# A decoder layer whose token mixer runs inside the expert gathers: PSUM banks divided anew in the first two tiles

## The chip, the cores and the metric

The kernel runs on one core of one Trainium2 chip. The core has five engines with a queue each: PE (TensorE, matrix products into PSUM), DVE (VectorE), ACT (ScalarE), POOL (GpSimd) and SP (SyncE, which here only issues transfers); 16 DMA engines move data between HBM and SBUF. Each engine works through its queue in order, and semaphores tie the queues together. PSUM, which PE writes and ACT and DVE read, has eight banks of 128 x 512 float32. The metric is the device time of one execution in microseconds, as a median over runs. Instructions that only wait or branch are not counted as busy.

## What is computed

One layer over 1024 tokens of width 1024. A token mixer of two head groups (gated linear attention, GLA, and retention) reads the normalised rows through one input projection and writes back through one output projection; both groups carry a state from chunk to chunk. Then every token picks 8 x 16 of 16384 experts by product keys, and each expert is one row `u` (a dot product with the token) and one row `v` (added to the result).

```python
def token_mixers(xn, w_in, ..., w_out):
    gq, gk, gv, gg, ga, rq, rk, rv, rg = split(xn @ w_in)
    o_gla = head_rmsnorm(gla_chunked(q, k, v, log_a)) * silu(gg)
    o_ret = head_layernorm(retention_chunked(q, k, v)) * silu(rg)
    return concatenate([o_gla, o_ret]) @ w_out

def peer(xt, w_q, subkeys, u, v):            # a block of tokens
    q = (xt @ w_q).reshape(t, 8, 2, 128)
    s = einsum('thcd,hcnd->thcn', q, subkeys)
    s_top, i_top = top_k(s, 16)              # per head and side
    cand = s_top[:, :, 0, :, None] + s_top[:, :, 1, None, :]
    best, pos = top_k(cand.reshape(t, 8, 256), 16)
    g = softmax(best)
    act = gelu(einsum('td,thkd->thk', xt, u[idx]))
    return einsum('thk,thkd->td', g * act, v[idx])

h = h + token_mixers(rmsnorm(h)); h = h + peer(rmsnorm(h)); h = rmsnorm(h)
```

## The kernel before

**Tiles and slots.** The tokens are eight tiles of 128 (a ninth, the meta tokens, only feeds the states). The expert part of tile t is 128 slots, one for each of 8 x 16 picks. For slot n POOL issues a gather of 128 rows `u|v`, 8 KB each, 1 MB in all (`gather`, L430); DVE multiplies and sums (L1364); ACT takes the Gelu and lays the coefficient on a diagonal (L996, L998, L1002); PE adds the weighted `v` rows into banks 6 and 7 (L764). The rows lie in a ring of eight buffers, and a gather waits until PE has read the buffer's last rows.

**What runs beside the slots.** While tile t is in its slots, the routing of tile t+1 has to be finished: its mixed rows are transposed, projected by `w_out` (`project_out`, L674), normed, transposed, projected to 16 queries (`query`, L693) and scored against the keys (`scores`, L712), and DVE searches the scores (`route`, L1236, four parts). The call `ahead` (PE L726, ACT L977) puts each piece at the slot that an `Ahead` table names. From tile 2 on `w_out`, `w_q` and the keys stay in SBUF (`STEADY`). During tiles 0 and 1 there is no room for them, since the mixer's weights lie there: they are streamed, 26 chunks of 512 KB through three buffers (`load_chunk`, L305).

**The mixer.** Its two groups are generators of steps on PE, ACT and DVE: `gla` has 16 steps for a tile (`GLA_STEPS`), `ret` 13. The meta tile and tiles 1 and 2 (numbered from 1) run ahead of all slots in the order `HEAD_ORDER` writes out, with the first routing in the middle as one block: tiles 0 and 1 of the mixer, the routing, then tile 2 while DVE searches. The other six tiles run inside slots: all their GLA steps in tile 0 (`WITH_GLA`), all their retention steps in tile 1 (`WITH_RET`). The normalised rows that retention needs a tile later go out to HBM (`keep_rows`) and come back (`load_rows`).

**Banks.** GLA uses banks 0 to 5 (`two_banks`, `att_ps`, `gates_ps`, `xT_ps`), retention banks 0, 1, 4 and 5 in tile 1, and the streamed routing banks 0 to 5 too. So the mixer stops while a routing streams:

```python
PAUSED = dict(mix=18, out=range(21, 29), ..., query=range(39, 55),
              score=range(56, 60), search=range(60, 118), ...)
GLA_SLOTS = {**spread(GLA_STEPS, range(0, 16)), **spread(GLA_STEPS * 5, range(60, 127))}
RET_SLOTS = {**spread(RET_STEPS, range(0, 13)), **spread(RET_STEPS * 5, range(60, 122))}
```

One mixer tile runs in slots 0 to 15, the routing pieces in slots 18 to 59, one chunk a slot, and five mixer tiles from slot 60 on. SP issues all these transfers in one hand-written order, each behind the waits of those ahead of it.

Of the kernel before, what the change touches and what calls it, by code (L numbers as in the profile page):

```python
# [11 lines left out]
P = 128  # L12
# [31 lines left out]
GLA_STEPS, RET_STEPS = 16, 13  # L44
HEAD_ORDER = "gggrrggggrrggg" "rrr" "ggrgrgrgrgrr"

# [26 lines left out]


def spread(steps, slots):
# [5 lines left out]
               score=range(45, 77, 8), search=range(52, 110), exp=106, publish=111)  # L81
PAUSED = dict(mix=18, out=range(21, 29), residual=(30, 31), root=32, norm=35, rows=36, query=range(39, 55),
              score=range(56, 60), search=range(60, 118), exp=115, publish=120, streamed=True)
GLA_SLOTS = {**spread(GLA_STEPS, range(0, 16)), **spread(GLA_STEPS * 5, range(60, 127))}
RET_SLOTS = {**spread(RET_STEPS, range(0, 13)), **spread(RET_STEPS * 5, range(60, 122))}
WITH_GLA = Ahead(mixing=GLA_SLOTS, **PAUSED)
WITH_RET = Ahead(mixing=RET_SLOTS, **PAUSED)

ADD_AT, FINAL_ROOT_AT, FINAL_NORM_AT = 0, 3, 6
HEAD_SEARCH, HEAD_PUBLISH = 3, 21  # L90
# [16 lines left out]

def chunk_read(T, c):

    if c == KC - 1:  # L110
        return "out_ps", 2 * T + 2
    n = c - KC
    if n >= 0 and n % 4 == 3:
        return "q_ps", 4 * T + n // 4 + 1
    before = c if c < KC else KC - 1 + n - n // 4
    return "used", (KC - 1 + HC - HC // 4) * T + before + 1
# [23 lines left out]
def layout(nc):  # L140
# [28 lines left out]
    for name, shape in (("xT", [P, KC, P]), ("xrow", [P, 2, D]), ("xn", [P, D]), ("gaT", [RANK + 1, P]),  # L169
# [4 lines left out]
                        ("mix_g", [P, M_GEND]), ("stat", [P, 4])):  # L174
        m[name] = g.put(name, shape)
# [19 lines left out]
    zone = Memory(nc, scratch)  # L195
    m["late"] = ret("_p", Memory(nc, base), [(zone, "ropeA rqk kz rT rqx att v gate o cen sq hstat mix hg rope")])
    m["late"]["xT"] = zone.put("xT_p", [P, 2, KC, P])
# [6 lines left out]
def program(nc, block, io, out, m, bank, mixed, rows_T, sem):  # L204
# [20 lines left out]
    att_ps = [bank[4], bank[5]]  # L225
# [6 lines left out]
    def two_banks(t):  # L232
        return bank[6:8] if t <= EARLY else bank[0:2]
# [20 lines left out]
    def scores_kept(g):  # L254
        return stream[:, 2 if g < 2 else 0, BANK * (g % 2):BANK * (g % 2 + 1)]
# [6 lines left out]
    def _(sp):  # L262
# [10 lines left out]
        def load_ret_constants(r, t0, t1):  # L273
            sp.dma_start(r["rope"][:], io["rope"][:, t0:t1, :]).then_inc(sem["ret_in"], 16)
# [16 lines left out]
        def load_rows(t):  # L291
            if t > EARLY + 2:
                sp.wait_ge(sem["rg_ps"], t - 2)
            sp.wait_ge(sem["xT_out"], 16 * (TILES - EARLY))
# [10 lines left out]
        def load_chunk(T, c):  # L305
            if c >= CHUNK_BUFS:
                name, count = chunk_read(T, c - CHUNK_BUFS)
                sp.wait_ge(sem[name], count)
            elif T:
                sp.wait_ge(sem["route"], ROUTE_STEPS * PARTS * T)  # L310
            if c < KC:
                source = io["w_out"][0, P * c:P * (c + 1), :]
            elif c < KC + HC:
                source = io["peer_w_q"][c - KC]
            else:
                source = io["subkeys_T"][:, D * (c - KC - HC):D * (c - KC - HC + 1)]
# [40 lines left out]

        sp.wait_ge(sem["cur"], 1)
# [7 lines left out]
        for t in range(EARLY + 1, TILES + 1):  # L366
            if t + 3 <= TILES:
                load_x(t + 3)
            if t < TILES:
                keep_rows(t + 1)  # L370
            store_gla(t)
            if t == EARLY + 1:
                for c in range(CHUNK_BUFS, CHUNKS):
                    load_chunk(1, c)

        sp.wait_ge(sem["gg_ps"], TILES)
        load_weights("wrqk", late, "w_late")
        load_weights("wrv wrg", late, "w_late")
        sp.wait_ge(sem["mixed_g_out"], 16 * TILES)
        load_rows(EARLY + 1)  # L380
        load_ret_constants(late, EARLY + 1, TILES + 1)
        load_rows(EARLY + 2)
# [5 lines left out]
        sp.wait_ge(sem["cur"], 2)  # L388
        for t in range(EARLY + 1, TILES + 1):
# [1134 lines left out]
```

## Time and profile before

| what | value |
|---|---|
| median of 3 runs | 3289.18 us (3287.64 to 3292.38) |
| the profiled execution, its own time | 3291.87 us |
| its span, first to last instruction | 3290.1 us |
| PE, PEld, DVE, ACT, POOL busy | 73%, 28%, 58%, 37%, 37% of the span |
| mean granted TensorE clock | 0.82 |
| bytes moved | 1180.59 MB, 359 GB/s over the span |
| of these, the gathers of expert rows | 1073.81 MB |

PEld is PE's loading of weights, which overlaps its products. The granted clock is the share of 2.4 GHz that TensorE was given, on average; it has two levels, 2.4 and 1.2 GHz. DMA share is the mean busy share of the 16 engines. The chain of waits is the work that ended last, followed back from the end: at each step to what released it. Its shares by engine are DMA 43%, PE 27%, DVE 11%, issue 8%, ACT 7%.

### The profile page before, as it was taken

The page shows a single profiled execution, that of the slowest core. Times are in us where ns is not written, and L with a number is a line of the kernel's source. Part 1 is how long each engine was busy: PE and PEld are TensorE (multiplying, and loading weights), DVE is VectorE, ACT ScalarE, POOL GpSimd, SP SyncE. Part 2 cuts the span into 40 slices and gives each one's busy share as a digit, 9 for nine tenths or more (in the row PEclk, how much of TensorE's full clock was granted, in tenths as well). Part 3 has the DMA queues.
Part 4 walks back from the last instruction along what each step waited for, and adds up shares of the span by engine and source line. Part 5 has one row for each costly group of instructions (what it writes and reads, how often), then busy time and mean ns, then how long its engine had stood idle before and what let it go on. Part 6 is the DMA issues. An engine that isn't in the chain of part 4 may idle for free.

```text
span 3290.1 us, 42134 instructions
## 1 busy us (share of the span) xinstructions
PE 2394.4 (73%) x12702; PEld 906.5 (28%) x12702; DVE 1916.4 (58%) x4600; ACT 1221.2 (37%) x3583; POOL 1229.8 (37%) x1092
## 2 busy tenths in 40 slices
PE   8686778886878876477677667876686668666666
PEld 4453243332234322132114211421142114111111
DVE  1255545664444766358756875686568656865454
ACT  3123435654432334243334333333433343333333
POOL 0001332221332223245544554455345534455554
PEclk9896998988889898697779777977797689766766
DMA  5225997777899778999999999999999999999997
GB/s 225 87 80 224 348 424 297 258 249 292 317 424 358 255 258 302 386 422 426 426 420 426 426 414 411 426 425 410 404 426 426 410 403 426 426 413 422 427 427 328
DMA packets 174258, 1180.59 MB, mean 359 GB/s; under 512 B 19089, under 2 KB 20258, under 8 KB 41650
## 3 DMA queue, kind: packets, MB, share of 16 engines
q0 software_dynamic: 147456, 1073.81, 80.2%
q1 hardware_dynamic: 26546, 103.74, 8.1%
q8 instruction: 115, 1.88, 0.2%
q14 instruction: 141, 1.16, 0.1%
HBM read 1165.94 MB, written 11.53 MB: 358 GB/s over the span
## 4 chain that ended last, share of the span: by engine, by line
DMA 43%; PE 27%; DVE 11%; issue 8%; ACT 7%; POOL 2%; SPq 2%; POOLq 0%; DVEq 0%; ACTq 0%
DMA rows<-in_peer_uv,idx_cur 36%; PE bank L764 10%; PE bank L458 9%; DVE rows L1364 4%; PE bank L683 3%; DMA stream<-in_peer_w_q 3%; POOL rows L438 2%; PE bank L706 2%; ACT diag L1002 2%; DMA stream<-in_w_out 1%; ACT coef L998 1%; DMA xn_next<-mixed_dram 1%; ACT acts L996 1%; ACT L996 1%; SPq L403 1%
## 5 line engine op out<-in xcount | busy, mean ns | idle before, releaser
L764 PE MATMUL bank<-rows,diag 64*64 64x512 f32 x8192 | 1412.5, 774 | 722.2 <-ACT diag L1002 690.1
L438 POOL DMA_INDIRECT rows<-in_peer_uv,idx_cur x1024 | 1206.0, 1178 | 1740.0 <-PE bank L764 1474.3
L1364 DVE SCALAR_TENSOR_TENSOR rows<-rows,xn_cur 128x1024 f32<-128x1024 f32 x1024 | 1248.6, 1222 | 825.3 <-DMA rows<-in_peer_uv,idx_cur 823.8
L996 ACT ACTIVATE acts<-dots 128x1 f32<-128x1 f32 x1024 | 208.2, 203 | 1495.5 <-DVE rows L1364 1466.8
L764 PEld LDWEIGHTS bank<-rows,diag 64*64 64x64 f32 x8192 | 280.1, 156 | 1675.8 <-issue 1659.8
L1002 ACT ACTIVATE diag<-cst,coef 128x64 f32<-128x64 f32 x1024 | 358.3, 350 | 95.4 <-ACT coef L998 1.1
L998 ACT ACTIVATE coef<-acts,g_cur 128x1 f32<-128x1 f32 x1024 | 303.9, 297 | 33.4
L706 PEld LDWEIGHTS bank<-xT_b,w_q 128*128 128x128 f32 x1280 | 151.8, 195 | 67.1 <-issue 59.8
L706 PE MATMUL bank<-xT_b,w_q 128*128 128x128 f32 x1280 | 167.1, 285 | 0.0
L427 POOL COPY idx_cur<-idx_next 128x16 uint32<-128x16 uint32 x64 | 23.6, 369 | 293.1 <-DVE idx_next L1331 272.0
L706 PE MATMUL bank<-xT_b,stream 128*128 128x128 f32 x768 | 100.1, 287 | 22.1 <-DMA stream<-in_peer_w_q 21.3
L706 PEld LDWEIGHTS bank<-xT_b,stream 128*128 128x128 f32 x768 | 92.7, 198 | 52.8 <-DMA stream<-in_peer_w_q 39.2
L683 PE MATMUL bank<-w_out,xT_b 128*128 128x512 f32 x160 | 85.7, 661 | 0.0
L1364 DVE DVE_READ_ACCUMULATOR rows<-rows,xn_cur 128x1 f32 x1024 | 83.7, 82 | 0.0
L996 ACT ACT_TABLE_LOAD x62 | 79.5, 1283 | 6.1 <-DVE rows L1364 5.1
L458 PE MATMUL bank<-wgv,xT 128*128 128x512 f32 x144 | 68.9, 626 | 2.6 <-DMA wgv<-in_wgv 2.6
L458 PE MATMUL bank<-wrqk_p,xT_p 128*128 128x512 f32 x96 | 55.1, 727 | 21.0 <-DMA xT_p<-rows_T_dram 18.7
L463 PE MATMUL bank<-cst,xn_next 128*128 128x128 f32 x128 | 22.9, 337 | 63.0 <-DMA xn_next<-mixed_dram 59.1
L458 PE MATMUL bank<-wgqk,xT 128*128 128x512 f32 (+1 forms) x144 | 64.4, 595 | 0.0
L458 PE MATMUL bank<-wgg,xT 128*128 128x512 f32 x128 | 58.2, 601 | 0.0
L683 PE MATMUL bank<-stream,xT_b 128*128 128x512 f32 x96 | 49.3, 643 | 12.2 <-DMA stream<-in_w_out 11.4
L1314 DVE TENSOR_TENSOR hot<-hot,topf 128x256 f32<-128x256 f32 x128 | 48.7, 422 | 6.7
(210 smaller groups left out, 1769.9 us busy)
## 6 DMA issues: line engine op xcount, KB each, us to landing
stream<-in_peer_w_q SPq DMA_DIRECT2D x48, 512.0 KB, 9.0
rows<-in_peer_uv,idx_cur POOLq DMA_INDIRECT x1024, 14.7
stream<-in_w_out SPq DMA_DIRECT2D x24, 512.0 KB, 9.8
w_q<-in_peer_w_q SPq DMA_DIRECT2D x3, 2560.0 KB, 54.6
xrow<-in_x SPq DMA_DIRECT2D x8, 512.0 KB, 3.6
h_ring<-in_x SPq DMA_DIRECT2D x8, 512.0 KB, 7.9
xn_next<-mixed_dram SPq DMA_DIRECT2D x8, 512.0 KB, 8.8
out_dram<-h_ring SPq DMA_DIRECT2D x8, 512.0 KB, 9.2
```

Of the source, the lines that this page charges most:

```text
L403: sp.dma_start(w_q[:, 5 * g:5 * g + 5], io["peer_w_q"].rearrange("n p (k c) -> p n k c", c=P)[:, 5 * g:5 * g + 5])\
L427: pool.tensor_copy(idx_cur[:, cols], idx_next[:, cols]).then_inc(sem["staged"], 1)
L438: pool.indirect_dma_start(out=rows[:, n % RR, :], out_offset=None, in_=io["peer_uv"], in_offset=bass.IndirectOffsetOnAxis(ap=idx_cur[:, n: ...
L458: last = mm(ps[:, skip:BANK], src[:, k, :], w[:, k, skip:BANK], start=(k == 0), stop=(k == KC - 1))
L683: last = mm(q_ps[half][:], xT_b[:, k, :], w[:, BANK * half:BANK * (half + 1)], start=(k == 0), stop=(k == KC - 1))
L706: last = mm(q_ps[g % 2][:, P * (n % 4):P * (n % 4 + 1)], w[:, k, :], xT_b[:, k, :], start=(k == 0), stop=(k == KC - 1))
L764: product = mm(o_ps[r][HALF * i:HALF * (i + 1), :], diag[toks, n % DR, :], rows[toks, n % RR, D + BANK * i:D + BANK * (i + 1)], start=(n = ...
L996: A(acts[:, one], dots[:, one], ACT.Gelu).then_inc(sem["gelu"], 1)
L998: A(coef[:, one], acts[:, one], ACT.Copy, scale=g_cur[:, one]).then_inc(sem["coef"], 1)
L1002: A(diag[:, n % DR, :], fold, ACT.Copy, scale=coef[:, one]).then_inc(sem["diag"], 1)
L1314: last = V.tensor_tensor(hh, hh, f4[:, h, c, :].unsqueeze(1).to_broadcast([P, TOPK, TOPK]), ALU.mult)
L1364: V.scalar_tensor_tensor(rows[:, n % RR, 0:D], rows[:, n % RR, 0:D], 1.0, xn_cur[:], ALU.mult, ALU.mult, accum_out=dots[:, n:n + 1]).then_ ...
```

## The change

Banks 0 to 3 now belong to the mixer and banks 4 and 5 to the streamed routing, in the first routing and in tiles 0 and 1. GLA's attention moves from banks 4 and 5 into banks 2 and 3, which the gates and the next tile's transposed rows use too; retention's attention moves into the halves of its own two banks, and its tiles alternate between banks 0, 1 and banks 2, 3. The waits follow the banks: GLA's attention scores now wait for the copy of the next tile's rows, its first product for the last tile's outputs, and queries 8 to 15 for the copied scores of the two groups ahead. The copied scores lie in `cand` instead of in the chunk buffers.

With that the tables are new. Mixer steps are spread evenly over nearly all slots, and the 26 chunks stand in every second slot beside them. SP's order is derived from the same tables, and the weights for tiles 2 to 7 (`w_out`, `w_q`, the keys) are issued when retention's last step is done, slot 113 instead of 121. The key chunks are streamed in the middle and at the end of the queries, instead of both at the end. Ahead of the slots, the third mixer tile (tile 2) and the first routing run interleaved in `LAST_ORDER`, q being a routing step.

```diff
+ROUTE_PE_STEPS = 30
 HEAD_ORDER = "gggrrggggrrggg" "rrr" "ggrgrgrgrgrr"
+LAST_ORDER = "gggrrggg" "qqqqqqqqq" "grr" "qqq" "qqqqqqqq" "q" "qqqqqqqq" "q" "ggrrgrggrgrgrgrgrr"
...
-GLA_SLOTS = {**spread(GLA_STEPS, range(0, 16)), **spread(GLA_STEPS * 5, range(60, 127))}
-RET_SLOTS = {**spread(RET_STEPS, range(0, 13)), **spread(RET_STEPS * 5, range(60, 122))}
...
+WITH_GLA = Ahead(mix=4, out=range(6, 22, 2), residual=(23, 24), root=25, norm=27, rows=28,
+                 query=[*range(31, 47, 2), *range(49, 65, 2)], score=(47, 48, 65, 66), search=spread(57, range(49, 112)),
+                 exp=110, publish=114, streamed=True, mixing=spread(GLA_STEPS * 6, range(0, 126)))
+WITH_RET = Ahead(mix=18, out=range(20, 36, 2), residual=(37, 38), root=39, norm=41, rows=42,
+                 query=[*range(45, 61, 2), *range(63, 79, 2)], score=(61, 62, 79, 80), search=spread(57, range(63, 118)),
+                 exp=117, publish=121, streamed=True,
+                 mixing={**spread(RET_STEPS, range(0, 13)), **spread(RET_STEPS * 5, range(13, 114))})
...
-    att_ps = [bank[4], bank[5]]
+    att_ps = [bank[2], bank[3]]
...
     def two_banks(t):
-        return bank[6:8] if t <= EARLY else bank[0:2]
+        if t <= EARLY:
+            return bank[6:8]
+        return bank[0:2] if t % 2 else bank[2:4]
+
+    def out_ps(streamed):
+        return bank[4:6] if streamed else q_ps
...
     def scores_kept(g):
-        return stream[:, 2 if g < 2 else 0, BANK * (g % 2):BANK * (g % 2 + 1)]
+        return cand[:, BANK * g:BANK * (g + 1)]
...
+                if k == 9 and t == TILES:
+                    sp.wait_ge(sem["gg_ps"], TILES)
+                    load_weights("wrqk", late, "w_late")
+                    load_rows(EARLY + 1)
+                    load_ret_constants(late, EARLY + 1, TILES + 1)
+                    load_weights("wrv wrg", late, "w_late")
+                    load_rows(EARLY + 2)
...
+            elif t > 1:
+                pe.wait_ge(sem["o_g"], 2 * (t - 1))
...
-                pe.wait_ge(sem["o_g"], 2 * (t - 1))
-                if t <= EARLY:
-                    pe.wait_ge(sem["o_r"], 2 * (t - 1))
+                if t < TILES:
+                    pe.wait_ge(sem["xT"], 2 * (t + 2))
...
-            if t > 1:
-                pe.wait_ge(sem["gate_r"], t - 1)
...
+            if t == EARLY + 1:
+                pe.wait_ge(sem["S_new"], TILES + 1)
+            elif t == EARLY + 2:
+                pe.wait_ge(sem["o_g"], 2 * TILES)
+            elif not meta:
+                pe.wait_ge(sem["R_new"], t if t <= EARLY else t - 1)
...
             if n % 4 == 0 and g >= 2:
-                pe.wait_ge(sem["qT"], 4 * T + g - 1)
+                pe.wait_ge(sem["sc" if streamed else "qT"], 4 * T + g - 1)
```

**PE, ahead of the slots.** The piece of PE's order around the first routing; `xn_next` and `stream` are the routing's operands, `wga`, `wgqk`, `wgv`, `wrv_h` and `log_a` the third mixer tile's. Before:

```order
L463 MATMUL bank<-cst,xn_next 128x128 x8
L683 MATMUL bank<-stream,xT_b 128x512 x16
L463 MATMUL bank<-cst,xn_next 128x128 x8
L706 MATMUL bank<-xT_b,stream 128x128 x128
L723 MATMUL bank<-stream,cand 128x128 x16
L478 MATMUL bank<-xT,wga 16x128 x8
L458 MATMUL bank<-wgqk,xT 128x512 x8
L458 MATMUL bank<-wrqk_h,xT 128x512 x8
L496 MATMUL bank<-w2b,gaT 128x256
```

With the change, from the gate product of that tile on:

```order
L552 MATMUL bank<-w2b,gaT 128x256
L516 MATMUL bank<-wgv,xT 128x512 x8
L521 MATMUL bank<-cst,xn_next 128x128 x8
L733 MATMUL bank<-stream,xT_b 128x512 x16
L565 MATMUL bank<-log_a,mix_g 128x256
L566 MATMUL bank<-log_a,mix_g 128x256
L568 MATMUL bank<-mix_g,log_a 128x2 x2
L516 MATMUL bank<-wrv_h,xT 128x512 x8
L521 MATMUL bank<-cst,xn_next 128x128 x8
L757 MATMUL bank<-xT_b,stream 128x128 x64
L774 MATMUL bank<-stream,cand 128x128 x8
L757 MATMUL bank<-xT_b,stream 128x128 x64
```

The routing no longer stands as one block ahead of tile 2: eight steps of tile 2 stand ahead of it, three inside, and the scores come in two halves.

**PE, tile 0.** The piece of slots 13 to 24 before (`rows,diag` x4 are one slot's four products, `wgv` and `log_a` a mixer tile's operands):

```order
L764 MATMUL bank<-rows,diag 64x512 x20
L463 MATMUL bank<-cst,xn_next 128x128 x8
L764 MATMUL bank<-rows,diag 64x512 x12
L683 MATMUL bank<-stream,xT_b 128x512 x2
L764 MATMUL bank<-rows,diag 64x512 x4
L683 MATMUL bank<-stream,xT_b 128x512 x2
L764 MATMUL bank<-rows,diag 64x512 x4
L683 MATMUL bank<-stream,xT_b 128x512 x2
L764 MATMUL bank<-rows,diag 64x512 x4
L683 MATMUL bank<-stream,xT_b 128x512 x2
```

With the change, slots 4 to 9:

```order
L521 MATMUL bank<-cst,xn_next 128x128 x8
L807 MATMUL bank<-rows,diag 64x512 x4
L552 MATMUL bank<-w2b,gaT 128x256
L807 MATMUL bank<-rows,diag 64x512 x4
L733 MATMUL bank<-stream,xT_b 128x512 x2
L516 MATMUL bank<-wgv,xT 128x512 x4
L807 MATMUL bank<-rows,diag 64x512 x4
L516 MATMUL bank<-wgv,xT 128x512 x4
L807 MATMUL bank<-rows,diag 64x512 x4
L733 MATMUL bank<-stream,xT_b 128x512 x2
L807 MATMUL bank<-rows,diag 64x512 x4
L565 MATMUL bank<-log_a,mix_g 128x256
```

A chunk's two products (`stream`) now stand in every second slot, with a mixer step (`wgv`, `log_a`) in most slots around it, where before one stood alone in each of consecutive slots.

**SP, at the end of tile 0.** `wrqk_p`, `wrv_p`, `wrg_p` are retention's weights for tiles 3 to 8, `xT_p` the rows it reads back, `o_g` a finished GLA tile. Before:

```order
L289 DMA rows_T_dram<-xT 128x1024
L281 DMA mixed_dram<-o_g 128x512 x2
L266 DMA wrqk_p<-in_wrqk 128x4096
L266 DMA wrv_p<-in_wrv 128x4096
L266 DMA wrg_p<-in_wrg 128x4096
L295 DMA xT_p<-rows_T_dram 128x1024
```

With the change:

```order
L329 DMA rows_T_dram<-xT 128x1024
L321 DMA mixed_dram<-o_g 128x512
L304 DMA wrqk_p<-in_wrqk 128x4096
L337 DMA xT_p<-rows_T_dram 128x1024
L314 DMA r_rope_p<-in_rope 128x576
L315 DMA r_mix_p<-in_mix_r 128x774
L317 DMA r_hg_p<-in_ret_norm_gain 128x128
L317 DMA r_hg_p<-in_ret_norm_bias 128x128
L304 DMA wrv_p<-in_wrv 128x4096
L304 DMA wrg_p<-in_wrg 128x4096
L337 DMA xT_p<-rows_T_dram 128x1024
L321 DMA mixed_dram<-o_g 128x512
```

Retention's weights and its first rows now stand ahead of the last store of `o_g`, where before they stood behind it.

## Rows read from the trace of the kernel before

**Rows 1.** Busy time by stretch: length, PE, PEld, DVE, ACT, POOL, PEclk, DMA share, GB/s.

```profile
296.00:375.00 79.00, 61.60 (x295) 24.11 (x296) 36.87 (x70) 43.62 (x103) 23.07 (x23) 0.85 0.83 314
375.00:497.00 122.00, 94.50 (x640) 48.64 (x638) 48.80 (x82) 40.86 (x129) 45.19 (x44) 0.99 1.01 422
497.00:802.00 305.00, 256.67 (x1198) 110.82 (x1198) 175.46 (x491) 166.65 (x352) 72.38 (x72) 0.91 0.73 262
802.00:880.00 78.00, 48.80 (x196) 17.28 (x200) 32.73 (x61) 25.71 (x64) 14.65 (x15) 0.76 0.86 322
880.00:1020.00 140.00, 109.94 (x712) 55.66 (x704) 59.04 (x101) 48.83 (x156) 51.09 (x51) 0.91 1.01 418
1020.00:1298.00 278.00, 225.41 (x932) 82.96 (x936) 181.14 (x495) 100.17 (x258) 69.43 (x68) 0.88 0.74 270
1298.00:1660.00 362.00, 233.31 (x1380) 78.96 (x1372) 221.80 (x534) 123.36 (x406) 159.96 (x141) 0.78 1.00 416
1660.00:1985.00 325.00, 227.61 (x1360) 77.76 (x1360) 220.54 (x533) 123.29 (x405) 154.01 (x136) 0.83 1.01 420
```

**Rows 2.** The copies that open tiles 1 and 2, tile xn_cur.

```profile
L1359 DVE COPY xn_cur<-xn_next x1: 694/694/694, 802.2 to 802.2; 128x1024 f32<-128x1024 f32 x1
...
L1359 DVE COPY xn_cur<-xn_next x1: 695/695/695, 1297.4 to 1297.4; 128x1024 f32<-128x1024 f32 x1
```

**Rows 3.** PE's groups, 375 to 497 us: busy, mean ns, idle before and releaser.

```profile
L706 PE MATMUL bank<-xT_b,stream 128*128 128x128 f32 x256 | 32.8, 281 | 10.0 <-DMA stream<-in_peer_w_q 10.0
```

**Rows 4.** PE's groups, 802 to 880 us, the projection that opens tile 1.

```profile
L458 PE MATMUL bank<-wrqk_p,xT_p 128*128 128x512 f32 x16 | 9.7, 761 | 18.7 <-DMA xT_p<-rows_T_dram 18.7
```

**Rows 5.** PE's groups, 1020 to 1298 us, two projections of equal shape.

```profile
L458 PE MATMUL bank<-wrqk_p,xT_p 128*128 128x512 f32 x80 | 45.5, 720 | 2.2 <-ACT stream L965 2.2
L458 PE MATMUL bank<-wrv_p,xT_p 128*128 128x512 f32 x80 | 37.0, 605 | 0.0
```

**Rows 6.** DMA of tile 0: all packets, and the streamed chunks to landing.

```profile
DMA packets 24724, 156.16 MB, mean 309 GB/s; under 512 B 2736, under 2 KB 2736, under 8 KB 8240
...
stream<-in_peer_w_q SPq DMA_DIRECT2D x16, 512.0 KB, 9.1
```

**Rows 7.** DMA of tile 1: all packets.

```profile
DMA packets 25214, 158.54 MB, mean 320 GB/s; under 512 B 2768, under 2 KB 3024, under 8 KB 8995
```

**Rows 8.** The chain of waits, 100 to 300 us: start, length, what.

```profile
192.55 0.61 ACT stream L965
...
214.20 0.87 DVE top L1248 x4
...
232.41 0.89 DVE top L1248 x4
...
295.63 0.70 DVE xn_cur L1359
```

**Rows 9.** The timeline ahead of the first routing: start, length, what, idle before.

```profile
124.59 1.94 PE L463 MATMUL bank<-cst,xn_next 128*128 128x128 f32 x8 [17.93 <-DMA xn_next<-mixed_dram]
```

**Rows 10.** POOL's timeline: the seventh gather and what it waited for.

```profile
296.47 1.91 POOL L438 DMA_INDIRECT rows<-in_peer_uv,idx_cur  x1 [18.03 <-DVE r_cen_h L1221]
```

**Rows 11.** PE's timeline inside a GLA tile: start, length, what.

```profile
603.87 1.16 PE L550 MATMUL bank<-gqs,gT 64*128 64x64 f32 x16
...
614.09 1.09 PE L764 MATMUL bank<-rows,diag 64*64 64x512 f32 x8
```

**Rows 12.** The chain of waits there: VectorE's copy of the next tile's rows.

```profile
603.01 0.68 DVE xT L1059
```

**Rows 13.** ScalarE's groups, 497 to 802 us: table loads ahead of the Gelu.

```profile
L996 ACT ACT_TABLE_LOAD x25 | 32.1, 1283 | 0.4
```

**Rows 14.** SyncE's queue at the end of tile 1: the weights for tiles 2 to 7.

```profile
1290.93 0.43 SPq L400 DMA_DIRECT2D w_out<-in_w_out  x1
```

**Rows 15.** Longest waits, 1290 to 1400 us: PE at the opening of tile 2.

```profile
PE bank L463 <- DMA xn_next<-mixed_dram: 36.4, 1, 36.4
```

**Rows 16.** What SyncE's queue waited for, 490 to 1300 us: total, times, longest.

```profile
SPq L285 <- DVE r_cen_p L1221: 283.2, 5, 72.3
```

More of the change, by code:

```diff
@@ L72, in __init__, with use_of @@
         self.search, self.streamed, self.mixing = search, streamed, mixing
+    def use_of(self, c):
+        if c < KC:
+            return next(n for n, k in self.out.items() if k == c)
+        if c in (keys_chunk(0), keys_chunk(2)):
+            return next(n for n, g in self.score.items() if g == (1 if c == keys_chunk(0) else 3))
+        return next(n for n, k in self.query.items() if query_chunk(k) == c)
 def spread(steps, slots):
@@ L356, in _, with streaming @@
         store_ret(2)
+        def streaming(T, n, at):
+            for c in range(CHUNK_BUFS, CHUNKS):
+                k = c - CHUNK_BUFS
+                if at.use_of(k) == n:
+                    load_chunk(T, c)
         sp.wait_ge(sem["cur"], 1)
@@ L365, in _ @@
             load_chunk(1, c)
[L366 to L382, printed above, removed]
+        done = 0
+        for n in range(SLOTS):
+            streaming(1, n, WITH_GLA)
+            for _ in range(WITH_GLA.mixing.get(n, 0)):
+                t, k = EARLY + 1 + done // GLA_STEPS, done % GLA_STEPS
+                done += 1
+                if k == 5 and t + 3 <= TILES:
+                    load_x(t + 3)
+                if k == 9 and t == TILES:
[5 more added lines that the diff above has]
+                    load_rows(EARLY + 2)
+                if k == 11 and t < TILES:
+                    keep_rows(t + 1)
+                if k == 15:
+                    store_gla(t)
         for c in range(CHUNK_BUFS):
@@ L387, in _ @@
         load_residual(2)
-        sp.wait_ge(sem["cur"], 2)
-        for t in range(EARLY + 1, TILES + 1):
-            if t > EARLY + 1 and t < TILES:
-                load_rows(t + 1)
-            store_ret(t)
-            if t == EARLY + 1:
-                sp.wait_ge(sem["mixed_r_out"], 16 * t)
-                load_mixed(2)
-                for c in range(CHUNK_BUFS, CHUNKS):
-                    load_chunk(2, c)
+        done = 0
+        for n in range(SLOTS):
+            streaming(2, n, WITH_RET)
+            for _ in range(WITH_RET.mixing.get(n, 0)):
+                t, k = EARLY + 1 + done // RET_STEPS, done % RET_STEPS
+                done += 1
+                if k == 6 and t + 2 <= TILES:
+                    load_rows(t + 2)
+                if k == 12:
+                    store_ret(t)
+                    if t == EARLY + 1:
+                        sp.wait_ge(sem["cur"], 2)
+                        sp.wait_ge(sem["mixed_g_out"], 16 * t)
+                        sp.wait_ge(sem["mixed_r_out"], 16 * t)
+                        load_mixed(2)
         sp.wait_ge(sem["rg_ps"], TILES)
@@ L682, in project_out @@
             for half in range(2):
-                last = mm(q_ps[half][:], xT_b[:, k, :], w[:, BANK * half:BANK * (half + 1)], start=(k == 0), stop=(k == KC - 1))
+                last = mm(out_ps(streamed)[half][:], xT_b[:, k, :], w[:, BANK * half:BANK * (half + 1)], start=(k == 0), stop=(k == KC - 1))
                 if k == KC - 1:
@@ L722, in scores @@
             for n in range(4):
[L723 removed]
+                last = mm(score_ps(g, streamed)[:, P * n:P * (n + 1)], qT[:, 4 * g + n, :], keys[:, n, :], start=True, stop=True)
             last.then_inc(sem["s_ps"], 1)
```

269 lines of the change are left out of this document (143 added, 126 removed).

## The prediction

> **What bounds the kernel now.** Read the busy time by stretch first [rows 1]: its edges are the ends of the kernel's phases. From 1660 us on a tile takes 325 us with the DMA engines full (share 1.01, 420 GB/s), and 136.5 MB go through; the gathers set that pace, and the change leaves it alone. Tile 2 takes 362 us at 416 GB/s, or 150.6 MB: 14.1 MB more than a later tile, the weights that become resident. Tiles 0 and 1, from 295.6 through 802.2 to 1297.4 us [rows 2, 8], take 506.6 and 495.2 us. There two pictures alternate. While a routing streams (375 to 497 and 880 to 1020 us) the DMA engines are full and PE is idle for 27.5 of 122 and 30.1 of 140 us, a good part of it waiting for chunks [rows 3]. While the mixer runs (497 to 802 and 1020 to 1298 us) it is the other way round: PE is busy for 257 of 305 and 225 of 278 us and the DMA share falls to 0.73 and 0.74. Each resource waits while the other works, and the change puts both kinds of work into the same slots.
>
> What could be had at most: in tile 0 PE is busy for 61.6 + 94.5 + 256.7 = 412.8 us, and the 156.16 MB that move [rows 6] need 372 us at 420 GB/s. In tile 1 PE is busy for 384.1 us and 158.54 MB [rows 7] need 377 us. So neither tile can come near the 325 us of a later one: PE's own work is the floor in tile 0, PE and DMA together in tile 1.
>
> **Ahead of the slots: nothing.** Today PE waits 17.9 us for the stored rows before the first routing [rows 9]. The change puts three projections there; sixteen matrix instructions of that kind take 37.0/5 = 7.4 us [rows 5], so 22 us, and the routing begins some 4 us later. Another projection and the decays stand between its output product and its second transposition, some 8 us more. Against that the first half of the scores comes after 8 queries instead of 16, and DVE, which today begins near 192 us [rows 8] and needs 232.4 - 214.2 = 18.2 us for each of four parts, can begin a few us earlier and is interrupted less. The indices should be out some 10 us sooner. But a gather beyond the sixth waits for the end of tile 2's mixing, 18.0 us today [rows 10], and tile 0 opens after DVE's tail of that tile. Seven of 29 mixer steps stand behind the publishing of the indices now, twelve with the change. I take 0, with 10 us either way.
>
> **Tile 0: -49 us.** Four terms.
> - The chunk waits go. A chunk's buffer is refilled when its reader is done and read again six slots later, at some 3.6 us a slot 21 us; a chunk lands in 9.1 us [rows 6]. PE's 27.5 idle us of the streaming stretch [rows 1] go: -27.5.
> - The mixer's own idle time stays in part. In the long stretch 80 steps cost 305 - 256.7 = 48.3 us of idle PE, 0.60 us a step; the first stretch has 17.4 us, of which 16 steps explain 9.6 and the opening 7.8. Of the 96 steps, 46 will stand in slots 6 to 66, where 26 routing pieces of about 2 us (a query is 16 instructions, and 256 of them took 32.8 us [rows 3]) stand ahead of them and fill such waits; there I count half. 50 x 0.6 + 46 x 0.3 + 7.8 = 51.6 us, against 48.3 + 17.4 = 65.7: -14.1.
> - The clock. The granted clock was 0.85 and 0.91 in the two mixing stretches, a mix of 2.4 and 1.2 GHz. At 0.91, 18% of 257 busy us lie at the lower level and would take half as long at the upper one, 23 us, and by the same sum 9 us in the first stretch. PE falls to the lower level after waits that become rarer but don't vanish; I take a third to a half, -12.
> - Retention's three 2 MB weights are loaded in the last ten slots instead of at the end: 6.3 MB beside ten slots' 10.7 MB is 40 us of DMA where PE needs 36: +5.
>
> New waits: the attention scores of GLA wait for the copy of the next tile's rows. In the trace these scores start at 603.87 us [rows 11] and the copy's last half runs from 603.01 to 603.69 [rows 12], so the wait would have been over. At worst it costs both halves, 1.4 us, in six tiles: 8 us. The Trainium skill (PSUM — Partial Sum Buffer, section "PSUM bank collisions raise a hardware error") says that two engines must not touch one bank and quadrant at the same time, so that waits have to be kept by bank and not by address: packing more tenants into fewer banks then costs a wait for each pair. By that rule tile 0 would gain 41 us instead of 49; by the row the wait is met before PE arrives, and I count 0. The spreading could also cost ScalarE table loads. The long stretch has 25 loads ahead of the Gelu, 1.283 us each, in five mixer tiles [rows 13]: five a tile, as many as a tile has steps with another table, so every such step already pays its reload and none is added. The Trainium skill (ScalarE: Activation LUTs, section "Rules for kernel authors") asks to do all of one table set before switching, and puts a load at about 2.7 us; one reload more for each tile would be an estimated 16 us by that page and 8 us by the row.
>
> **Tiles 1 and 2: -67 us.**
> - Tile 1 opens with PE waiting 18.7 us for retention's rows [rows 4], which stand behind the last store. With the change they are issued some eight slots before it: -18.7.
> - The streaming stretch's 30.1 idle us go, as in tile 0.
> - 65 steps cost 52.6 idle us, 0.81 each. Of 78 steps, 40 stand beside routing pieces: 38 x 0.81 + 40 x 0.4 = 47 us, against 52.6 + 10.5 for the 13 opening steps: -16.
> - The clock: wrqk's 80 instructions took 45.5 us and wrv's 37.0, though they are of one shape [rows 5]; 8.5 us in one line. With 0.76 and 0.88 of the clock in the two mixing stretches the same sum as above gives up to 39 us; I take -18.
> - Retention ends in slot 113. The last 14 slots are then paced by their 14.9 MB, 35 us, not by PE, whose part of them is 14 x 1.1 us [rows 11]: +20.
> - The resident weights are issued at 1290.9 us now [rows 14] and some 40 us sooner with the change. Their 14.1 MB cost the same 33.6 us of DMA in tile 1's end as in tile 2; only the rest of tile 2's 37 extra us goes, where PE stood 36.4 us for mixed rows that were queued behind those weights [rows 15]: -4.
>
> The sum is 3291.87 - 49 - 67 = 3176 us for the profiled execution, 1.8 us of it outside the span of 3290.1. The median of the runs lies 2.7 us below that execution, so **3174 us**.
>
> **The rivals.**
> 1. The idle time stays with every step and the clock stays as it is; only the chunk waits and the late rows go. Then tile 0 gains 27.5 - 5 and tiles 1 and 2 gain 18.7 + 30.1 - 20 + 4, in all 55: 3234 us. For it: in the mixing stretches PE, ACT and DVE wait for each other step by step, and slots without a step still cost a turn of all three. Against it: routing pieces need nothing of the step beside them.
> 2. The overlap is nearly complete: tile 0 ends at PE's work at the upper clock, 413 - 32 + 8 = 389 us or 163 MB at 420 GB/s, 388 us, and tiles 1 and 2 at their bytes, (158.5 - 6.3 + 150.6)/0.42 = 721 us. That is -118 and -136: 3035 us. Against it: two resources both over 95% busy in a chain of in-order queues, which no stretch with mixing shows.
> 3. Slower: SP's queue holds the chunks back. It issues each chunk in one order with the stores, and one store held the queue for 72.3 us, five of them 283.2 us [rows 16]. A chunk has 21 us between release and use and needs 9.1, so up to 12 us of holding are hidden; every us beyond costs 52 chunks 52 us. From 12 + 122/52 = 14.4 us of holding on the kernel is slower by more than 0.2%; at 17 us it is 3174 + 5 x 52 = 3434 us. Against it: those long waits stood for things several slots away, and the new order has each store at the slot where its producer stands.
> 4. No difference: the head loses 10 us and bursts of projections (three or four in consecutive slots) empty the ring of eight rows as often as the streaming did; the gain cancels near 3289 us.
>
> **How the numbers follow.** A change of 0.2%, 6.6 us, is about what a measurement of this kernel can tell from none. My forecast 0.62, rival 1 0.18, rival 2 0.08, rival 3 0.07, rival 4 0.05. The range takes in rival 1 and reaches half way to rival 2: 3095 to 3240 us. Faster 0.88, same 0.05, slower 0.07.
>
> **What would show it.** In the changed profile: tile 0 opening near 296 us and lasting about 458 us; tile 1 opening without a wait for xT_p; DMA share near 0.85 throughout both tiles instead of 1.01 and 0.73; chunk waits of PE under 5 us in all; a granted clock above 0.92 in both; tile 2 near 330 us. A tile 0 of over 480 us with PE idle for the diagonal in every slot is rival 1; PE idle for chunks is rival 3. The forecast is wrong if tiles 0 to 2 together stay above 1325 us (1364 now) or fall below 1170.

## The result and the profile after

The changed kernel takes 3262.89 us (median of 4 runs, 3260.83 to 3267.36) against 3288.41 us before on the same chip (4 runs): a ratio of 0.9924, with a 95% interval of 0.9907 to 0.9942. It is faster, by 25 us and not by the 115 us of the forecast, and the time lies above the range. The profiled execution took 3262.62 us with a span of 3260.8 us. Tile 0 begins at 294.1 us (295.6 before), tile 1 at 795.9, tile 2 at 1276.8, tile 3 at 1630.5. So the head gave 1.5 us, tile 0 4.8, tile 1 14.3, tile 2 7.8; all later tiles together 0.9. The head's 1.5 us say little: in the profiles of the experiments below, whose work ahead of the slots is the same, tile 0 begins between 292.0 and 301.3 us. Tiles 0 to 2 together take 1336.4 us, above the 1325 that the forecast named as a sign of being wrong.

Busy time by stretch of the changed kernel: tile 0, tile 1, tile 2 (length, PE, PEld, DVE, ACT, POOL, PEclk, DMA share, GB/s).

```profile
294.10:795.90 501.80, 414.82 (x2144) 186.85 (x2148) 258.93 (x644) 246.03 (x581) 139.06 (x136) 0.91 0.86 316
795.90:1276.80 480.90, 391.72 (x1848) 159.72 (x1848) 269.86 (x653) 173.55 (x476) 146.49 (x136) 0.87 0.88 330
1276.80:1630.50 353.70, 235.74 (x1368) 79.76 (x1368) 221.19 (x532) 123.18 (x408) 153.92 (x138) 0.76 1.00 418
```

The two pictures of [rows 1] are mixed into one, as the change says: a DMA share of 0.86 and 0.88 over both tiles, near the forecast's 0.85. But PE is busy for 415 of 502 us, 83%, which is what the mixing stretches had before (257 of 305, 84%), and its clock did not rise: 0.91 and 0.87, where the same two tiles had 0.92 and 0.87. What PE waited for, in the longest waits of tile 0, tile 1, and of slots 6 to 65 and 66 to 127 of tile 0 (total us, times, longest):

```profile
PE bank L807 <- ACT diag L1048: 98.3, 48, 16.4
...
PE bank L807 <- ACT diag L1048: 92.3, 54, 4.2
...
PE bank L807 <- ACT diag L1048: 30.8, 19, 4.0
...
PE bank L807 <- ACT diag L1048: 51.2, 28, 4.2
```

One line each: no wait for a chunk is left [rows 3], none for xT_p [rows 4]. All of PE's waiting is for the diagonal of the slot. Before the change, the longest waits of tile 0 and the wait for the diagonal in tile 1, then the busy time of the two tiles, were:

```profile
PE bank L764 <- ACT diag L1002: 77.3, 50, 12.2
PE bank L706 <- DMA stream<-in_peer_w_q: 10.0, 13, 1.7
PE bank L683 <- DMA stream<-in_w_out: 5.7, 5, 2.1
...
PE bank L764 <- ACT diag L1002: 76.6, 46, 5.6
```

```profile
295.60:802.20 506.60, 412.77 (x2132) 183.57 (x2132) 261.62 (x645) 251.22 (x583) 140.64 (x137) 0.92 0.81 308
802.20:1297.40 495.20, 383.54 (x1828) 155.68 (x1832) 272.25 (x652) 174.11 (x474) 134.99 (x132) 0.87 0.84 319
```

A sum of waits counts each wait in full, also where it begins ahead of its tile: of the first one of tile 0, 16.4 us, only 4.3 lie behind 294.1. PE's idle time inside a tile, its length less PE's busy time, is free of that. It went from 93.8 to 87.0 us in tile 0 and from 111.7 to 89.2 in tile 1. The chunk waits (15.7 us in tile 0, 13.5 in tile 1) and the 18.7 us for xT_p were taken away, and some 9 and 10 us of that came back as waiting for diagonals.

How such a wait comes about is seen in the chain of waits (start, length, what), here behind the fourth step of a GLA tile, the one that makes log_a:

```profile
575.15 0.64 PE bank L552 x2
...
575.81 0.38 ACT log_a L885
...
576.21 1.28 ACT L887
...
577.50 0.42 ACT log_a L887
...
577.94 1.28 ACT L889
...
579.23 0.52 ACT log_a L889
...
579.77 0.04 DVE log_a L1129
...
580.12 1.23 DVE rows L1422 x2
...
581.37 0.21 ACT acts L1042
...
581.61 0.30 ACT coef L1044
...
581.99 0.36 ACT diag L1048
```

and in the timeline of VectorE and of PE at the same place (idle time before in brackets):

```profile
579.77 0.42 DVE L1129 SCALAR_TENSOR_TENSOR log_a<-bank,log_a 128x256 f32<-128x256 f32 x1 [9.79 <-ACT log_a L889]
...
582.49 1.78 PE L807 MATMUL bank<-rows,diag 64*64 64x512 f32 x8 [2.06 <-ACT diag L1048]
```

PE ends its piece of the step at 575.8; ScalarE takes 3.9 us for it, two table loads among them; VectorE, which has stood idle for 9.8 us in front of its own piece, does it in 0.4 us and only then the dot product of the next slot; ScalarE turns that into a coefficient and a diagonal; at 582.3 PE may go on. That is a turnaround of 6.6 us, in which PE had one slot's product and one projection to do and then stood for 2.1 us. The Trainium skill (PSUM — Partial Sum Buffer, section "Engine vs sequencer instructions") says that ScalarE and VectorE work through strict FIFO queues and that matrix products run in program order; the trace agrees: the dot product, whose rows had landed (VectorE has no wait for gathered rows in tile 0), did not pass the step in front of it.

At the opening of tile 1 there is a new wait: first VectorE's timeline, then from the DMA issues the last GLA store (KB, us from issue to landing).

```profile
810.32 0.76 DVE L1211 TENSOR_TENSOR r_rqk_p<-bank,r_rope_p 128x256 f32<-128x256 f32 x2 [6.69 <-DMA mixed_dram<-o_g]
```

```profile
mixed_dram<-o_g SPq DMA_DIRECT2D x1, 256.0 KB, 16.6
```

The store of `o_g` now stands behind 6.3 MB of retention weights, lands 16.6 us after its issue, and retention may not write over that region before. PE's waits in the first 13 slots of tile 1 fell all the same, from 32.5 us (18.7 for xT_p and 13.8 for diagonals) to 14.7.

### The profile page after: what moved, and what is told of

Read it like the earlier page. It is cut to its first block, busy times and chain, and to the rows that moved or that the text cites. A ratio compares the mean times of both kernels' runs of the same rounds, so it can differ in the third digit from the quotient of the medians.

```text
span 3260.8 us, 42129 instructions
## 1 busy us (share of the span) xinstructions
PE 2410.7 (74%) x12702; PEld 917.4 (28%) x12702; DVE 1913.0 (59%) x4600; ACT 1212.7 (37%) x3583; POOL 1258.2 (39%) x1092
## 4 chain that ended last, share of the span: by engine, by line
DMA 37%; PE 33%; DVE 11%; issue 8%; ACT 7%; POOL 2%; SPq 2%; DVEq 0%; POOLq 0%; ACTq 0%
DMA rows<-in_peer_uv,idx_cur 34%; PE bank L807 12%; PE bank L516 10%; DVE rows L1422 4%; PE bank L733 3%; PE bank L757 3%; POOL rows L496 2%; ACT diag L1048 2%; ACT coef L1044 1%; DMA xn_next<-mixed_dram 1%; SPq L463 1%; ACT acts L1042 1%; DVE topi L1311 1%; PE bank L536 1%; SPq L465 1%
## 5 line engine op out<-in xcount | busy, mean ns | idle before, releaser
L807 PE MATMUL bank<-rows,diag 64*64 64x512 f32 x8192 | 1429.4, 783 | 746.6 <-ACT diag L1048 712.1
L496 POOL DMA_INDIRECT rows<-in_peer_uv,idx_cur x1024 | 1235.7, 1207 | 1685.7 <-PE bank L807 1408.7
L485 POOL COPY idx_cur<-idx_next 128x16 uint32<-128x16 uint32 x64 | 22.3, 349 | 288.2 <-DVE idx_next L1389 263.4
L757 PE MATMUL bank<-xT_b,stream 128*128 128x128 f32 x768 | 109.0, 303 | 4.9 <-DMA stream<-in_peer_w_q 4.0
L757 PEld LDWEIGHTS bank<-xT_b,stream 128*128 128x128 f32 x768 | 100.9, 213 | 34.7 <-issue 27.3
L1341 DVE FIND_INDEX8 pos<-best,cand 128x8 uint32<-128x256 f32 x128 | 52.0, 419 | 0.0
L1336 DVE MAX8 best<-cand 128x8 f32<-128x256 f32 x128 | 48.0, 417 | 0.8
```

The source lines that it names most:

```text
L496: pool.indirect_dma_start(out=rows[:, n % RR, :], out_offset=None, in_=io["peer_uv"], in_offset=bass.IndirectOffsetOnAxis(ap=idx_cur[:, n: ...
L757: last = mm(out_ps(streamed)[g % 2][:, P * (n % 4):P * (n % 4 + 1)], w[:, k, :], xT_b[:, k, :], start=(k == 0), stop=(k == KC - 1))
L807: product = mm(o_ps[r][HALF * i:HALF * (i + 1), :], diag[toks, n % DR, :], rows[toks, n % RR, D + BANK * i:D + BANK * (i + 1)], start=(n = ...
L1336: last = V.max(best[:, h, eight], sums[h])
L1341: last = V.max_index(pos3[:, h, eight], best[:, h, eight], sums[h])
```

## The experiments

Theory T: in tiles 0 and 1 the time is set by turnarounds. A mixer step of slot n stands ahead of the dot product of slot n+1 in VectorE's queue and of its coefficient in ScalarE's, so PE's next slot product waits for PE's own step to come back through ACT and DVE. Theory F, the prediction's: waits belong to steps, 0.6 us each, and routing pieces beside them fill them. Theory D: the chunks slow the gathers. T2, in the later expectations, is T made narrower: a wait for the diagonal is the turnaround less the work that PE finds in the slot behind the step. All ratios are to the kernel before on the chip of that run. Differences in us compare medians from several chips, on which the kernel before took 3288 to 3293 us, so they are good to a few us.

**Old slots, new banks.** The tables of before, on the new banks and SP's new rules:

```diff
...
-                 exp=110, publish=114, streamed=True, mixing=spread(GLA_STEPS * 6, range(0, 126)))
...
+PAUSED = dict(mix=18, out=range(21, 29), residual=(30, 31), root=32, norm=35, rows=36,
+              query=[*range(39, 47), *range(49, 57)], score=(47, 48, 57, 58), search=None, exp=115, publish=120, streamed=True)
...
+GLA_SLOTS = {**spread(GLA_STEPS, range(0, 16)), **spread(GLA_STEPS * 5, range(60, 127))}
+RET_SLOTS = {**spread(RET_STEPS, range(0, 13)), **spread(RET_STEPS * 5, range(60, 122))}
+WITH_GLA = Ahead(mixing=GLA_SLOTS, **PAUSED)
+WITH_RET = Ahead(mixing=RET_SLOTS, **PAUSED)
```

> The new banks and the new order of SP with the old tables of slots: one mixer tile in slots 0 to 15, the routing's chunks in consecutive slots with the mixer paused, five mixer tiles from slot 60 on. Theory T (turnaround: in tiles 0 and 1 PE waits for the diagonal of the next slot, which stands behind the mixer step of the slot ahead in ACT's and DVE's queues; spreading the steps and pieces does not shorten these waits): spreading was worth next to nothing, so tile 0 near 503 us, tile 1 near 477 us (495.2 less the wait for xT_p), tile 2 near 354 us, in all 3255 to 3272 us. Theory F (the prediction's: routing pieces beside mixer steps fill the waits): undoing the spreading brings back the 57 idle us of the two streaming stretches, in all 3295 to 3320 us. Theory D (the chunks, spread over more slots, slow the gathers beside the mixer): tile 0 below 490 us.

Measured: 3290.23 us, ratio 0.9992 (0.9982 to 1.0002). Tile 0 510.7 us, tile 1 495.8, tile 2 361.2: the kernel before again, and D is out. T missed as well, and F by 5 us from the other side: the tables are worth 27 us (22 by the ratios). But not by the overlap alone: with the old table the retention weights are issued later and nearer to the store, VectorE waits 18.6 us for that store at the opening of tile 1 instead of 6.7, and the resident weights go out in slot 121 again. The longest waits of PE in tile 0 of this kernel, and the tile's busy time:

```profile
PE bank L807 <- ACT diag L1048: 79.9, 48, 11.9
PE bank L757 <- DMA stream<-in_peer_w_q: 9.4, 11, 1.9
PE bank L733 <- DMA stream<-in_w_out: 4.7, 5, 1.8
```

```profile
292.00:802.70 510.70, 413.95 (x2132) 183.26 (x2132) 261.33 (x645) 250.13 (x583) 141.85 (x137) 0.92 0.82 310
```

With the tables spread nothing is left of the chunk waits, 14.1 us in these lines, and PE's idle time inside the tile falls only from 96.8 to 87.0 us: the overlap exchanged part of one wait for the other.

**Shorter queries.**

```diff
-            for k in range(KC):
+            for k in range(1 if streamed and T else KC):
```

> Leaves out seven of the eight products of each streamed query of token tiles 1 and 2 (those in tiles 0 and 1 of the slots); chunks, copies and waits stay. That is 7/8 of 37.5 us of PE in tile 0 and about as much in tile 1. T: a piece's PE time adds to the chain that sets the time, so each of the two tiles becomes 25 to 32 us shorter, 3200 to 3212 us in all. F: half of it stood in waits, which come back: 12 to 16 us a tile, 3230 to 3240 us. D: PE is not what binds, 3255 to 3265 us.

Measured: 3250.52 us, ratio 0.9869 (0.9852 to 0.9886). Tile 0 is 488.1 us, 13.7 less, inside F's span and not T's; tile 1 477.6, 3.3 less, below both. The total lies in none of the three spans. Tile 0 of this kernel by stretch, and its waits:

```profile
299.90:788.00 488.10, 392.56 (x1920) 159.82 (x1924) 258.57 (x645) 245.93 (x581) 138.33 (x136) 0.89 0.87 325
```

```profile
PE bank L807 <- ACT diag L1048: 106.9, 54, 16.4
```

Taking 32.8 us of products out of tile 0 lowered PE's busy time by 22.3 us at a clock of 0.89 instead of 0.91, and 8.6 us came back as waiting. So in tile 0 routing pieces do fill part of the waits: this half of F stands.

**VectorE's steps one slot later, and both engines' steps one slot later.** The first takes the change in VectorE's loop alone, the second the same line in ScalarE's too:

```diff
                 if mixing is not None:
-                    for _ in range(at.mixing.get(n, 0)):
+                    for _ in range(at.mixing.get(n - 1, 0)):
                         next(mixing)
```

> VectorE does the mixer step of slot n one slot later, behind the dot product of slot n+1. T: that takes VectorE's step and the dot (1.2 us and 0.4 to 2.3 us) out of the way from a mixer step to the next diagonal, in some 47 waits of tile 0 and 57 of tile 1: the waits for the diagonal fall from 98 and 90 us to 40 to 60 us, 3170 to 3200 us in all. F and D: the diagonal is not what costs, within 10 us of 3263.

> ScalarE and VectorE both do the mixer step of slot n one slot later, so that the diagonal of slot n+1 waits for no mixer step of slot n. T: waits for the diagonal fall below 40 us a tile, some of it comes back as waits of PE's own mixer steps; 3140 to 3190 us in all, and not above the kernel with only VectorE's steps moved. F and D: within 10 us of 3263.

Measured: 3159.01 us, ratio 0.9593 (0.9577 to 0.9609), and 3141.22 us, ratio 0.9542 (0.9521 to 0.9564). The same instructions with the same pieces of work take 104 and 122 us less. Tiles 0 and 1 of the first, by stretch, then PE's longest waits in them:

```profile
293.10:737.70 444.60, 396.54 (x2148) 179.33 (x2148) 257.61 (x645) 244.43 (x581) 142.92 (x136) 0.96 0.91 348
737.70:1177.50 439.80, 374.77 (x1844) 155.21 (x1840) 270.49 (x653) 170.72 (x476) 147.77 (x136) 0.90 0.94 370
```

```profile
PE bank L807 <- ACT diag L1048: 56.4, 38, 16.4
...
PE bank L807 <- ACT diag L1048: 64.3, 35, 6.7
```

The first is faster than T's span (3170 to 3200), because PE's work got shorter with its waits: 396.5 us instead of 414.8 in tile 0 at a clock of 0.96, 374.8 instead of 391.7 in tile 1 at 0.90. The waits fell to 56 us, inside T's 40 to 60, and to 64, above it; of the 98 us that the two tiles became shorter, some 35 are PE's shorter busy time at the higher clock. With both engines' steps moved the waits are 45.5 and 54.0 us, above the 40 that T named, and the time is inside its span.

**Steps two slots later.** The same lines with `n - 2`.

> ScalarE's and VectorE's mixer steps two slots later instead of one. Turnaround theory: with one slot most of the turnaround is already out of the way (the waits left are the opening's 16 us and those behind steps 13 to 15), so little is left to gain: 3115 to 3145 us. Rival: PE's mixer steps now wait for the steps they depend on, in place of the products, 3145 to 3180 us.

Measured: 3115.17 us, ratio 0.947 (0.9454 to 0.9487), the fastest version here; at the edge of T's span. Tiles 0 and 1 by stretch, and PE's waits in tile 0:

```profile
294.30:722.90 428.60, 398.05 (x2163) 185.98 (x2164) 259.57 (x645) 244.88 (x582) 156.86 (x138) 0.95 0.95 367
722.90:1124.00 401.10, 357.18 (x1826) 148.69 (x1824) 271.71 (x654) 173.61 (x474) 150.07 (x135) 0.93 0.98 397
```

```profile
PE bank L807 <- ACT diag L1048: 28.6, 14, 16.4
PE bank L605 <- DVE xT L1117: 7.4, 2, 3.9
PE bank L628 <- DVE S_mid L1163: 5.8, 4, 2.9
```

PE is now busy for 93% and 89% of the two tiles at a DMA share of 0.95 and 0.98: both resources work at once, which is what the change set out to reach. The rival's waits of PE's own steps appear, 13 us in tile 0, among them the new wait of the attention scores for the next tile's copy (L605), which was 0.3 us in the changed kernel.

**Old slots with both engines' steps one slot later.**

> The old tables of slots with the new banks, and ScalarE's and VectorE's mixer steps one slot later. If moving the steps and spreading them are independent, the gain of 122 us comes here too: 3290 - 122 = 3168 us. T2: the move takes some half of the diagonal's waits (80 and 87 us) here as well, and the clock gives some 10 us a tile, but the streaming stretches stay DMA-bound with their chunk waits: 3185 to 3220 us; spreading is then worth 45 to 80 us with the steps moved, against 27 without.

Measured: 3223.45 us, ratio 0.9783 (0.9756 to 0.9809). This is 3 us above T2's span. Not independent: moving the steps is worth 67 us on the old tables and 122 on the new ones, and spreading is worth 27 us without the move and 82 with it (69, 126, 22 and 79 by the ratios). In tile 0 16 us of chunk waits stay, as before, and PE waits 12.9 us for the next tile's copy (L605).

**Longer steps.** One more VectorE instruction behind each step of tile 0:

```diff
...
                         next(mixing)
+                        if first:
+                            extra[0] += 1
+                            V.tensor_reduce(m["cred"][:], gain2[:, 0:512], AX.X, ALU.add).then_inc(sem["extra"], 1)
+                            dve.wait_ge(sem["extra"], extra[0])
```

> The changed kernel with one more VectorE instruction (a sum over 512 elements into a spare column, some 0.6 to 0.7 us with the wait for its own end) behind each of the 96 mixer steps of tile 0; nothing that is computed changes. Turnaround theory: each of the 47 waits for the diagonal behind a step grows by it and some of the other 49 steps begin to wait, tile 0 is 30 to 55 us longer, 3293 to 3320 us in all. Rival P (VectorE is busy for half of tile 0 and has room; PE's own work sets the time): within 10 us of 3263.

Measured: 3303.55 us, ratio 1.0035 (1.0021 to 1.005). Tile 0 is 540.0 us, 38.2 more. The tile's row, the stretch and the waits:

```profile
L1452 DVE TENSOR_REDUCE cred<-gain x96: 666/678/687, 295.3 to 829.0; 128x1 f32<-128x512 f32 x96
```

```profile
292.20:832.20 540.00, 431.56 (x2144) 191.93 (x2148) 324.21 (x741) 246.31 (x581) 151.66 (x136) 0.87 0.82 297
```

```profile
PE bank L807 <- ACT diag L1048: 120.1, 55, 16.4
```

VectorE is busy for 324 of 540 us, far from full, and still 96 x 0.68 = 65 us of its work cost 38 us: 21.8 in PE's waits and 16.7 in PE's work at a clock of 0.87. P is out; the turnaround sets the time.

**One step a slot, and empty slots grouped.** Two other tables for the 96 GLA steps, the second a pattern of 21 slots with "." for an empty one, six times over:

```diff
-                 ... mixing=spread(GLA_STEPS * 6, range(0, 126)))
+                 ... mixing=spread(GLA_STEPS * 6, range(0, 96)))
```

> The changed kernel with the 96 GLA steps of tile 0 in slots 0 to 95, one in each, instead of three in four slots up to 125. If a wait is shorter where the next slot holds another step (0.54 us of waiting for each step in the dense stretch before the change, 1.09 in slots 66 to 127 of the changed kernel), the waits of slots 6 to 96 come to 40 to 55 us, against 82 us for slots 6 to 127 now; the 31 slots without a step then run at the gathers' pace, some 2.5 us each, 78 us, so that tile 0 is 500 to 515 us and the whole within 3258 to 3278. Rival N (every step costs the same wait wherever it stands): 80 us of waits again and tile 0 above 530 us.

```diff
-                 ... mixing=spread(GLA_STEPS * 6, range(0, 126)))
+                 ... mixing=placed("0 1 2 3 4 . . 5 6 7 . . . 8 9 10 11 12 13 14 15", 0, 6))
```

> The changed kernel with another table for tile 0: the five slots in 21 that hold no GLA step stand behind steps 4 and 7, which give ACT and DVE almost nothing to do, and no longer behind 2, 5, 8, 11 and 15; the number of steps and slots, the routing's pieces and tile 1 stay. Theory T2: a wait for the diagonal is the turnaround of a mixer step (its work on ACT and DVE, the next dot and the next coefficient) less the work that PE finds in the slot behind it. Then the waits behind step 15 (21.9 us in six tiles) fall to some 11, those behind 2, 5, 8 and 11 (21.6 us) to some 5, new ones behind 4 are below 5: the waits of tile 0 fall from 98 to 70 to 80 us and tile 0 from 502 to 475 to 485 us, 3238 to 3248 us in all. Rival N (the waits follow from the number of steps, one each, wherever they stand): tile 0 stays within 5 us of 502, 3258 to 3268 us.

Measured: 3276.6 us, ratio 0.9953 (0.9939 to 0.9966), with a tile 0 of 514.7 us; and 3268.85 us, ratio 0.9931 (0.9915 to 0.9948), with a tile 0 of 498.2 us. With one step a slot, PE's waits in slots 6 to 95 (the longest of that stretch):

```profile
PE bank L807 <- ACT diag L1048: 56.6, 39, 3.5
```

That is 56.6 us for 90 steps, 0.63 a step; the changed kernel had 51.9 us for 69 steps in the same slots, 0.75 a step. Denser steps wait less each, a little above the span expected, and what is gained is lost in the 32 slots at the end that run at the gathers' pace. With the empty slots grouped T2 failed: the waits behind step 15 did fall, from 21.9 to 11.7 us, and those behind 2, 5, 8 and 11 from 21.6 to 8.4, but some 20 us came back behind steps 3, 4 and 7, and tile 0 lost only 3.6 us, within the 5 that N gave. A wait is not settled by the one slot behind its step: with an empty slot next, what ScalarE is late with is met one or two slots further on. That carrying over is argued from where the waits moved, and no run took it by itself. The rest of this kernel's time is tile 1's opening again: its last steps stand closer together, and VectorE waits 11.9 us for the store.

**Both: steps one slot later, empty slots grouped** in both tables; for retention:

```diff
-                 mixing={... **spread(RET_STEPS * 5, range(13, 114))})
+                 mixing={... **placed("0 . . 1 2 . . . 3 4 . . 5 6 7 8 9 10 11 12", 13, 5)})
```

> Both kinds of mixer step one slot later, and empty slots grouped in both tables (tile 0 as in the kernel with grouped empties; tile 1 behind retention's steps 0, 2 and 4). T2: the waits that are left (behind steps 13 to 15 of GLA, 25 us, and 9 to 12 of retention, 27 us) meet the next tile's projections; each tile gains 8 to 20 us over the kernel with both moved, 3105 to 3130 us in all. N: within 8 us of 3141.

Measured: 3143.66 us, ratio 0.9556 (0.954 to 0.9572), no different from 3141.22. N holds.

**Late loads back.** Retention's weights and rows behind the last store of `o_g`:

```diff
-                if k == 9 and t == TILES:
...
                 if k == 15:
                     store_gla(t)
+                if k == 15 and t == TILES:
...
```

> The changed kernel, but retention's weights, its first rows and its constants are issued behind the last store of the GLA output, as before the change; nothing else moves. If the early issue is worth what the prediction put on it, PE waits at the opening of tile 1 for xT_p again and tile 1 is 14 to 19 us longer, 3276 to 3283 us in all; tile 0's last 35 us, without 6.3 MB, are 0 to 5 us shorter. If the early issue only exchanged one wait for another (VectorE's 6.7 us for the store behind the weights), the difference is below 8 us.

Measured: 3273.67 us, ratio 0.9945 (0.9925 to 0.9964); the interval overlaps that of the changed kernel, so the total settles little. In the profiled execution, the slowest of the five, tile 0 is 502.3 us, no shorter, and tile 1 493.7, 12.8 more. PE's waits in its first 70 us:

```profile
PE bank L807 <- ACT diag L1048: 11.9, 7, 4.2
PE bank L516 <- DMA xT_p<-rows_T_dram: 9.6, 1, 9.6
PE bank L516 <- DMA wrv_p<-in_wrv: 0.6, 1, 0.6
```

The wait for xT_p is there again. It is a little under the 14 to 19 us expected and not the mere exchange of one wait for another: by this one profile the earlier issue is worth some 13 us net of VectorE's wait for the store.

## Why the prediction was wrong, point by point

- **Ahead of the slots: nothing.** Tile 0 opens 1.5 us earlier; within the 10 us given, and less than profiles differ.
- **Chunk waits, -27.5 and -30.1.** They went. But these figures took all idle time of the streaming stretches for chunk waits. The trace had 15.7 and 13.5 us of those, 4.8 us for mixed rows in tile 1, and some 10 us in each stretch for diagonals, which are of the other kind.
- **The mixer's own idle time, -14.1 and -16: the step that failed.** "80 steps cost 48.3 us, 0.60 us a step" was read as a price that belongs to a step wherever it stands. It was measured where nearly every slot held a step. Slots 66 to 127 had 73 steps before and 39.0 us of waiting for diagonals, 44.6 with the wait of 5.6 us that ends in tile 1: 0.61 us a step. With the change they have 46 steps and 51.2 us, 1.11 a step: a third fewer steps, and the waiting did not fall. In slots 6 to 65, with routing pieces, it is 30.8 us for 46 steps, 0.67. So the halving by routing pieces was about right, and the base to be halved nearly doubled. PE is idle for 87.0 us of tile 0 where 51.6 was forecast; beside the chunk waits at their measured size the right term was +9 us for tile 0 and +10 for tile 1. How the price follows from what stands beside a step is settled only in part: the run that put the steps closer and left all else shows the same direction and less of it, 0.63 us a step against 0.75. PE's wait in slots 66 to 127 before:

```profile
PE bank L764 <- ACT diag L1002: 39.0, 29, 3.1
```

- **The clock, -12 and -18.** PE's busy time went from 412.8 to 414.8 us and from 383.5 to 391.7. The forecast tied this term to rarer waits, and the waits did not become rarer (48 for diagonals in tile 0 and 54 in tile 1, 50 and 46 before). Where they did, it came: 396.5 and 374.8 us with VectorE's steps moved.
- **Late weights, +5; the last 14 slots at the DMA's pace, 35 us.** No wait in tile 0 stands for the weights; the last 14 slots took 36.7 us.
- **xT_p, -18.7.** PE's waits in the first 13 slots fell by 17.8 us. The wait behind the store that the new order brought in (6.7 us) was not named; PE had other work beside most of it.
- **Tile 2, -4.** It gave 7.8 us: PE's wait for mixed rows [rows 15] is 27.0 us now. But the forecast had all 14.1 MB of weights leave tile 2 for the end of tile 1, with tile 2 near 330 us; SP's transfers in tile 2 fell only from 14.1 to 10.2 MB, and it takes 353.7 us.
- **The attention scores' new wait, 0, and the table loads, none added.** PE stood 0.3 us at L605 in tile 0, so the wait was met before PE arrived, as the row had it; 7.4 us with the steps two slots later. ScalarE loads a table ahead of the Gelu 62 times in the span, as before.

Together: the profiled execution was to take 3176 us and took 3262.6. Of the 87 us between them 52 are PE's idle time in tiles 0 and 1 and 40 its busy time, and the rest of the span gives 6 back. (The sum gives 3173 us for the median, not 3174, and half way to rival 2 is some 3105, not 3095; neither bears on the outcome.)

The gain of the change, 29 us of the span, is 14 us in tile 1, 8 in tile 2, 5 in tile 0 and 1.5 ahead of it. In tile 1 it is mostly the earlier issue on SP (some 13 us in the run that takes it back); for tile 2 no run takes the earlier issue by itself. The overlap itself gave little more than tile 0's 5 us. Of the rivals' signs rival 1's came: a tile 0 of over 480 us with PE waiting for diagonals, though in 48 slots of 128 and not in every one. Its 3234 us is 29 us off, as it still counted the chunk waits as a gain, and rival 4's 3289 is 26 us off on the other side. Rival 1's argument "PE, ACT and DVE wait for each other step by step" was the right one, and the forecast set it aside for "routing pieces need nothing of the step beside them". That is true and does not help: the slot product behind them does.

## What to carry to other kernels

When two phases with opposite bottlenecks are laid over each other, look first at what makes the idle engine wait in the phase that keeps its pace. If it is a turnaround through other in-order queues, the overlap refills much of what it takes away: change the order inside those queues first (here one line in one or two loops, worth 104 to 148 us), and then the overlap pays (82 us instead of 27). An idle time divided by the number of steps is not the price of a step: here it was 0.61 us where nearly every slot held a step and 1.11 where fewer did.

## What the runs showed that had not been expected

- PE's busy time for the same products moved by 9% with its waits: in tile 0 431.6 us at a granted clock of 0.87 (longer steps), 414.8 at 0.91, 396.5 at 0.96. So waiting was paid for more than once: 21.8 us more of it came with 16.7 us more of busy time, and 41.9 us less of it with 18.3 us less.
- The last store of `o_g`, 256 KB, took 16.6 us to land when it was issued 29 us behind 6.3 MB of weights, 21.8 us at 25 us behind them (empty slots grouped) and 26.9 us at 18 us (old slots); issued ahead of them (late loads back) it took 2.0 us.
